# Sums of squares and the scale's sums moved to TensorE in the first stage of a hybrid state-space block

## The chip, the cores and the metric

One Trainium2 chip with 8 cores in two dies of four. All cores run the same program on their own part of the tokens, and no core waits for another. The metric is the device time of the slowest core in microseconds. An execution that is profiled gives a span (first to last instruction) for every core and a trace of each engine: TensorE (PE for matmuls, PEld for weight loads), VectorE (DVE), ScalarE (ACT), GpSimd (POOL) and SyncE (SP, which only issues loads here).

## The reference

One layer, SEQ = 2048 tokens of D = 1024 channels, batch 1:

```
mod = silu(c) @ w_ada + b_ada ; sh1, sc1, gt1, sh2, sc2, gt2 = split(mod, 6)
h   = rms_norm(x, g_norm_mix) * (1 + sc1) + sh1
u, p = split(h @ w_in)                       # 512 + 512 columns
y   = gelu(s5_mixer(u, ...))                 # diagonal complex SSM, 32 groups x 16 channels, 64 states
val, gate = split(y @ w_glu + b_glu) ; y_ssm = val * sigmoid(gate)
y_pool = multiscale_pool(p, ...)             # trailing windows 2, 4, 8, 16
x   = x + gt1 * (concat(y_ssm, y_pool) @ w_out)
h   = rms_norm(x, g_norm_ffn) * (1 + sc2) + sh2
v, g = split(h @ w_up) ; g = causal_dwconv(g)
x   = x + gt2 * ((silu(g) * v) @ w_down)
out = rms_norm(x, g_norm_final)
rms_norm(x, g) = x * rsqrt(mean(x*x over channels) + 1e-6) * g
```

## The kernel before

Each core owns 256 tokens, but its state at their start depends on all earlier ones, so it projects a window of 2048 tokens to `u` (and only its own 256 and a few before them to `p`). The window is 16 tiles of 128 tokens. Everything is worked out in pairs of a rounded high and a low part: `x_h` + `x_l`, `wu_h` + `wu_l`, three products for each.

The order of all engines is written out by hand, with semaphores between them; within an engine nothing overtakes.

**Start.** SyncE loads `cols` (small vectors), `c` spread over all partitions (`csl`), eight tiles of `w_ada` for the scale, the first `x_raw`, the four parts of `wu_raw`, then the rest in a fixed order. VectorE multiplies each of the eight `ada` tiles by silu(c) and sums it into a column (`scale_sums`), makes `a1` = (1 + sc1) * g (`scale_in`), and ScalarE scales the weights to `wu_h` (`wu_hi`), VectorE the rest to `wu_l`.

**Projection.** For tile n ScalarE rounds `x_raw` to `x_h` (`x_high`), VectorE subtracts to `x_l` (`x_low`), and TensorE runs `u_tile(n)`: 16 passes with `x_h` and 8 with `x_l`, 512 columns each, into bank n % 6. The norm isn't applied before but behind the product: `u_out(n)` on VectorE multiplies each token's row by its inverse root mean square and adds the bias. For that ScalarE squares and sums each token row (`squares(n)`), for which the same tokens are loaded a second time, rows on partitions (`xr` into `x_row`, two buffers, each next load issued by ScalarE). `window_start` and `window_end` turn the sums of 4, 4 and 8 tiles into inverse roots, with a square root on ScalarE and a Newton step. The sums of shift (`shift_sums`, weights `w_adr`, in four column groups of 32), the bias (`u_bias`: 8 products with the column of `b1` spread over 128 outputs) and the norm of the core's own 280 tokens (`own_norm`: 8 products with ones) run on TensorE between the tiles.

**Tables.** VectorE makes the angles (`prep_angles`), an exponential (`prep_powers`), the tables `lc`, `ls` (`prep_tables`), weights for eight steps, and a base of 32 powers (`base_levels`); then 16 rounds of `powers_parts` and `powers_sum` into `t_buf` (three buffers), each transposed by TensorE (`flip_powers`) in the tiles 11 to 15 (`ROUNDS`) and copied to `e` by ScalarE (`e_copy`). The input maps `it` (`in_step` 0 to 7) stand between the rounds. `behind` says what follows which round.

**Own tokens.** `own_normed`, `own_scaled`, `own_high`, `own_low` make the pair `hp`; `pool_in` projects them (four banks' worth of 24 products of 280 columns) after tile 10, with `pool_out` on ScalarE.

After tile 15 TensorE multiplies `u` with `e` (L1438) and the rest of the kernel follows: start state (`st_red`), scan, output, GLU, output projection, and the gated MLP, whose 22 blocks are two thirds of the time and aren't touched.

Of the kernel before, what the change touches and what calls it, by code (L numbers as in the profile page):

```python
# [24 lines left out]
P = 128  # L25
CORES = 8
D = 1024
# [96 lines left out]
def build(nc, I):  # L124
# [27 lines left out]
    tbase, tbase2 = (at(n, 6 + 4 * i, [P, G, BASE]) for i, n in enumerate(("tbase", "tbase2")))  # L152
    lc, ls = (at(n, 15 + 2.375 * i, [P, NM, G]) for i, n in enumerate(("lc", "ls")))
# [7 lines left out]
    def col(name, i=0, n=1):  # L161
# [8 lines left out]
    xr = [at(f"x_row{i}", 93.25 + 4 * i, [P, D]) for i in range(2)]  # L170
# [4 lines left out]
    csl = at("c_silu", 135.25, [P, D])  # L175
# [10 lines left out]
    tbase_tmp = [at(f"tbase_tmp{i}", o, [P, G, BASE // 2]) for i, o in enumerate((137.3125, 148.25))]  # L186
# [57 lines left out]
    ld_csl = [sem(f"ld_csl{i}") for i in range(2)]  # L244
    ld_wu = [sem(f"ld_wu{i}") for i in range(4)]
    ld_x = [sem(f"ld_x{i}") for i in range(2)]
    ld_xr = [sem(f"ld_xr{i}") for i in range(2)]
# [8 lines left out]
    x_hi, x_lo, u_mm, u_ev, bias_mm, sq_row, root_in, root = (sem(n) for n in (  # L256
        "x_hi", "x_lo", "u_mm", "u_ev", "bias_mm", "sq_row", "root_in", "root"))
# [36 lines left out]
    ROUNDS = {11: range(0, 3), 12: range(3, 6), 13: range(6, 9), 14: range(9, 12), 15: range(12, 16)}  # L294
# [24 lines left out]
    def _(sp):  # L319
        sp.dma_start(cols[:], I["cols"]).then_inc(ld_cols, 16)  # L320
        sp.dma_start(csl[:], I["c"].to_broadcast([P, D])).then_inc(ld_csl[0], 16)

        def load_ada(i):
# [3 lines left out]
            src = I["w_ada"][0, i] if i < KD else I["w_adr"][0, i - KD]  # L327
# [12 lines left out]
        def load_mac(n):  # L340
# [8 lines left out]
            src = I["w_ada"][1, n - 3 * KD] if n >= 3 * KD else I["w_adr"][1 + n // KD, n % KD]  # L349
# [8 lines left out]
        load_x(2)  # L358
        for i in range(KD, KD + 2):
            load_ada(i)  # L360
        load_x(3)
        for i in range(KD + 2, KD + 6):
            load_ada(i)
        load_x(4)
        for n in range(2):
            sp.dma_start(xr[n][:], I["xr"][:, n, :]).then_inc(ld_xr[n], 16)
        for i in range(KD + 6, 2 * KD):
            load_ada(i)
        load_x(5)
        sp.dma_start(xo[:], I["xo"]).then_inc(ld_xo, 16)  # L370
        load_x(6)

        sp.wait_ge(ada_sc, KD)
        sp.wait_ge(ada_sh, KD)
        load_x(7)
        for u in range(U_GLU):
            load_unit(u)
        for n in range(8, 12):
            load_x(n)
# [7 lines left out]
        for n in range(13, NTILE):  # L387
            load_x(n)
# [46 lines left out]
    def _(act):  # L435
# [100 lines left out]
        for n in range(NTILE):  # L536
            if n >= 2:
                x_high(n)
# [1197 lines left out]
```

## Time and profile before

| | |
|---|---|
| median of 3 runs | 548.12 us (544.61 to 550.6) |
| the profiled execution | 549.4 us |
| its span, slowest core (core 2) | 547.7 us |
| spans of the 8 cores | 536.6 to 547.7 us |
| TensorE busy, whole span | 465.0 us (85%) |
| VectorE busy | 353.0 us (64%) |
| ScalarE busy | 215.5 us (39%) |
| GpSimd busy | 84.6 us (15%) |
| mean granted TensorE clock, core 2 | 0.902 |
| read from HBM | 91.89 MB |

The granted clock is a share of full speed, 2.4 GHz. Busy times of one engine can be added; a busy TensorE may still run slowly. "Idle before" in a row is time in which the engine stood still just ahead of the instruction, and the name behind it is what ended that time.

### The profile page before, as it was taken

What the parts mean: (1) busy time and instruction counts of PE and PEld (TensorE: products, weight loads), DVE (VectorE), ACT (ScalarE), POOL (GpSimd) and SP (SyncE); (2) the same over time, 40 slices, a digit from 0 to 9 for tenths busy, and PEclk for the clock granted to TensorE, in tenths of its full rate; (3) what the DMA queues carried; (4) which work ended last, traced back from release to release, by engine and by line L of the source; (5) the groups of instructions that cost most, each with busy time, mean ns of one, the idle gap of its engine ahead of it and who ended that gap; (6) DMA issues with size and microseconds to landing.
All of it is one profiled execution on the core that took longest, in us unless ns stands there. A gap on an engine that the chain in (4) does not pass through costs nothing.

```text
span 547.7 us, 9507 instructions; the slowest of 8 cores (536.6 to 547.7 us)
## 1 busy us (share of the span) xinstructions
PE 465.0 (85%) x3176; PEld 405.4 (74%) x3176; DVE 353.0 (64%) x738; ACT 215.5 (39%) x340; POOL 84.6 (15%) x85
## 2 busy tenths in 40 slices
PE   0099996794798998869898993899999999999994
PEld 0077675584676896248766792899999999999993
DVE  2688854894999588763310116678788776676753
ACT  1234528833233205002741334443444434444343
POOL 2000000000000498500843562000000000000000
PEclk9999999897888888758687997899999999999995
DMA  7999894483011407734949632067676665665402
GB/s 237 319 287 294 266 270 153 115 205 147 35 39 38 117 1 207 246 60 118 357 129 344 244 121 100 1 238 274 224 264 232 231 192 166 190 197 180 156 1 77
DMA packets 31023, 96.83 MB, mean 177 GB/s; under 512 B 7104, under 2 KB 8256, under 8 KB 30464
## 3 DMA queue, kind: packets, MB, share of 16 engines
q1 hardware_dynamic: 28384, 88.36, 50.6%
q10 hardware_dynamic: 2592, 7.87, 4.7%
q8 instruction: 26, 0.43, 0.3%
q14 instruction: 21, 0.17, 0.1%
HBM read 91.89 MB, written 1.05 MB: 170 GB/s over the span
## 4 chain that ended last, share of the span: by engine, by line
PE 53%; DVE 15%; DMA 13%; issue 7%; SPq 5%; ACT 5%; DVEq 1%; ACTq 0%
PE bank L1639 12%; PE bank L1299 10%; PE bank L1300 10%; PE bank L1301 10%; DMA x_row<-xr 5%; DMA mod_raw<-w_adr 4%; SPq L410 4%; DMA wu_raw<-wu 3%; PE bank L1438 3%; PE bank L1309 2%; ACT x_row L445 1%; DVE t_tmp L980 1%; DVE t_buf L985 1%; DVE scratch L823 1%; DVE t_buf L977 1%
## 5 line engine op out<-in xcount | busy, mean ns | idle before, releaser
L467 ACT CAST w_h<-w_raw 128x1024 fp32r<-128x1024 f32 x82 | 84.6, 1048 | 65.8 <-PE bank L1301 48.9
L1299 PE MATMUL bank<-h_h,w_h 128*128 128x258 f32 (+1 forms) x352 | 100.5, 285 | 8.2 <-DVE h_l L1243 8.2
L1301 PE MATMUL bank<-h_h,w_l 128*128 128x258 f32 (+1 forms) x352 | 100.2, 285 | 0.0
L1300 PE MATMUL bank<-h_l,w_h 128*128 128x258 f32 (+1 forms) x352 | 100.1, 284 | 0.0
L992 DVE TENSOR_TENSOR w_l<-w_raw,w_h 128x1024 fp32r<-128x1024 f32 x66 | 79.6, 1221 | 18.4 <-ACT w_h L467 18.4
L1299 PEld LDWEIGHTS bank<-h_h,w_h 128*128 128x128 f32 x352 | 67.9, 193 | 8.6 <-issue 8.6
L1300 PEld LDWEIGHTS bank<-h_l,w_h 128*128 128x128 f32 x352 | 68.0, 193 | 0.0
L1301 PEld LDWEIGHTS bank<-h_h,w_l 128*128 128x128 f32 x352 | 67.6, 192 | 0.0
L1367 PE MATMUL bank<-wu_h,x_h 128*128 128x512 f32 x120 | 51.5, 430 | 5.6 <-ACT x_h L440 5.6
L1639 PE MATMUL bank<-hid_h,w_h 128*128 128x256 f32 x176 | 49.8, 283 | 2.4 <-DVE w_l L992 2.4
L1639 PE MATMUL bank<-hid_h,w_l 128*128 128x256 f32 x176 | 49.8, 283 | 0.0
L1639 PE MATMUL bank<-hid_l,w_h 128*128 128x256 f32 x176 | 49.8, 283 | 0.0
L1368 PE MATMUL bank<-wu_l,x_h 128*128 128x512 f32 x120 | 49.5, 413 | 0.0
L709 POOL TENSOR_TENSOR w_l<-w_raw,w_h 128x1024 fp32r<-128x1024 f32 x16 | 37.9, 2375 | 44.1 <-ACT w_h L467 44.0
L1639 PEld LDWEIGHTS bank<-hid_h,w_h 128*128 128x128 f32 x176 | 33.7, 191 | 2.6 <-issue 2.6
L1367 PEld LDWEIGHTS bank<-wu_h,x_h 128*128 128x128 f32 x120 | 24.3, 203 | 13.2 <-issue 8.7
L1372 PE MATMUL bank<-wu_h,x_l 128*128 128x512 f32 x120 | 32.8, 410 | 1.5 <-DVE x_l L894 1.5
L1639 PEld LDWEIGHTS bank<-hid_h,w_l 128*128 128x128 f32 x176 | 33.7, 192 | 0.0
L1639 PEld LDWEIGHTS bank<-hid_l,w_h 128*128 128x128 f32 x176 | 33.7, 191 | 0.0
L726 POOL TENSOR_TENSOR cl<-c_in,x 128x512 f32<-128x512 f32 x4 | 4.2, 1055 | 181.1 <-PE bank L1410 181.1
L1372 PEld LDWEIGHTS bank<-wu_h,x_l 128*128 128x128 f32 x120 | 23.1, 198 | 6.6 <-issue 2.3
L1368 PEld LDWEIGHTS bank<-wu_l,x_h 128*128 128x128 f32 x120 | 24.4, 203 | 4.8 <-issue 0.2
(303 smaller groups left out, 915.3 us busy)
## 6 DMA issues: line engine op xcount, KB each, us to landing
w_raw<-units SPq DMA_DIRECT2D x82, 512.0 KB, 4.8
mod_raw<-w_adr SPq DMA_DIRECT2D x24, 512.0 KB, 9.3
x_raw<-xu SPq DMA_DIRECT2D x16, 512.0 KB, 7.5
x_row<-xr ACTq DMA_DIRECT2D x14, 512.0 KB, 6.6
ada<-w_ada SPq DMA_DIRECT2D x8, 512.0 KB, 10.8
ada<-w_adr SPq DMA_DIRECT2D x8, 512.0 KB, 9.2
mod_raw<-w_ada SPq DMA_DIRECT2D x8, 512.0 KB, 5.3
x_own<-xo SPq DMA_DIRECT2D x2, 1120.0 KB, 12.0
```

What stands on the lines that cost most here:

```text
L410: sp.dma_start(tm[s * H:(s + 1) * H, gs, s * H:], kern[rows, :, 0:P - s * H]).then_inc(ld_tm[q], 16)
L467: A.copy(wh[u % NH][:], raw[u % NR][:]).then_inc(ring_hi, 1)
L709: TT(wl[u % NH][:], raw[u % NR][:], wh[u % NH][:].bitcast(F32), ALU.subtract).then_inc(ring_lo_p, 1)
L992: TT(wl[u % NH][:], raw[u % NR][:], wh[u % NH][:].bitcast(F32), ALU.subtract).then_inc(ring_lo_d, 1)
L1299: T.matmul(out, sh, mh, start=first, stop=False)
L1300: T.matmul(out, sh, ml, start=False, stop=False)
L1301: return T.matmul(out, sl, mh, start=False, stop=last)
L1367: T.matmul(ps[n % 6][:], xh[n % 2][:, k], wuh[:, k], start=k == 0, stop=False)
L1368: T.matmul(ps[n % 6][:], xh[n % 2][:, k], wul[:, k], start=False, stop=False)
L1372: last = T.matmul(ps[n % 6][:], xl[n % 2][:, k], wuh[:, k], start=False, stop=k == KD - 1)
L1438: last = T.matmul(ps[r % 4][:, g % 4 * P:(g % 4 + 1) * P], ee[:, h, g, :], us[:, h, g, :], start=h == 0, stop=h == 1)
L1639: last = T.matmul(o, s[u % NH][:, ks], m[j % 2][:], start=j == 0 and k % 2 == 0 and n == 0, stop=j == NF - 1 and n == 2, skip_group_check= ...
```

## The change

- The token rows `xr` and all their loads are gone. `squares(n)` on ScalarE now squares `x_raw` of the tile (channels on partitions) in two halves into `sq_x`, TensorE sums the eight blocks with ones into four column groups (`sum_rows`), ScalarE copies these rows out (`rows_out`), and one more product with ones makes the column of sums by token (`sum_column`). All of it is inside `u_tile`, after the third and the seventh pair of passes. The next load of `x_raw` waits for both halves of the squares.
- The scale's sums run on TensorE in column groups with rows of `w_adr` (`scale_sums`, `scale_columns`); `csl` and its load are gone.
- The bias and the own norm use column groups of 32 and a second product that spreads the sum (`bias_rows`, `bias_spread`, `own_norm`, `own_spread`).
- VectorE starts with `prep_steps`, `prep_angles` and the powers while the first loads run; the scale, `weights_low` and `x_low(1)` stand inside the exponential. The base, its levels and the input maps come earlier; the windows are 4, 4, 4, 2 and 2 tiles.
- `pool_in` follows tile 9 instead of 10, the flips begin in tile 10; bank 5 holds the sums, so `u` cycles over five banks from tile 6 on. `b_in` is loaded ahead of `x_raw` 9 and later, `c_in` after the last sums. `x_own` has a buffer of its own.

```diff
-    ROUNDS = {11: range(0, 3), 12: range(3, 6), 13: range(6, 9), 14: range(9, 12), 15: range(12, 16)}
+    ROUNDS = {10: range(0, 2), 11: range(2, 4), 12: range(4, 7), 13: range(7, 10), 14: range(10, 13), 15: range(13, 16)}
+    U_BANK = (0, 1, 2, 3, 4, 6) + tuple((n - 6) % 5 for n in range(6, NTILE))
...
         def load_x(n):
             if n >= 2:
                 sp.wait_ge(x_lo, n - 1)
+                sp.wait_ge(sq_hi, 2 * n - 2)
...
         sp.wait_ge(own_full, KD)
         for i in range(2):
             sp.dma_start(b_in[i][:], I["ssm"][:, i]).then_inc(ld_b, 16)
-        load_x(12)
+        for n in range(9, NTILE):
+            load_x(n)
+
+        sp.wait_ge(sq_mm, 2 * NTILE)
         for i in range(2):
             sp.dma_start(c_in[i][:], I["ssm"][:, 2 + i]).then_inc(ld_c, 16)
...
         def squares(n):
-            act.wait_ge(ld_xr[n % 2], 16 * (n // 2 + 1))
-            A.activation(xr[n % 2][:], xr[n % 2][:], ACT.Square, accum_out=stat[:, 0, n:n + 1]).then_inc(sq_row, 1)
-            if n + 2 < NTILE:
-                act.wait_ge(sq_row, n + 1)
-                A.dma_start(xr[n % 2][:], I["xr"][:, n + 2, :]).then_inc(ld_xr[n % 2], 16)
+            for h in range(2):
+                if n:
+                    act.wait_ge(sq_mm, 2 * n + h - 1)
+                A.activation(sq_x[h][:], xraw[n % 2][:, KD // 2 * h:KD // 2 * (h + 1)], ACT.Square).then_inc(sq_hi, 1)
+
+        def rows_out(n):
+            act.wait_ge(sq_mm, 2 * n + 2)
+            if n >= 2:
+                act.wait_ge(sq_row, n - 1)
...
+            A.copy(sum_row[n % 2][:, 0:P + n], ps[SUM_BANK][:, 0:P + n]).then_inc(sq_ev, 1)
...
+        for n in range(2, NTILE):
+            x_high(n)
...
+            squares(n)
...
+            rows_out(n)
+            if n == 4:
+                power_tables()
+                weight_tables()
+            if n == 5:
+                bias_out()
+                own_squares()
             if n == 7:
                 unit_high(0)
                 unit_high(1)
...
+                own_scaled(range(4))
             if n == 8:
...
                 own_high(0)
                 own_scaled(range(4, KD))
                 own_high(1)
+                unit_high(2)
+                unit_high(3)
...
+        prep_powers([nothing] * 8 + [scale_in, nothing, weights_low, lambda: x_low(1)])
...
+        x_low(7)
+        own_normed()
+        unit_low(0)
+        unit_low(1)
+        own_low(0)
+        x_low(8)
+        unit_low(2)
+        unit_low(3)
+        own_low(1)
         window_start(4, 8)
+        dve.wait_ge(tab_ready, 2)
+        dve.wait_ge(ld_b, 32)
+        in_step(0)
+        in_step(1)
+        window_end(4, 8, 3)
         u_out(4)
         u_out(5)
         x_low(9)
...
+        def sum_rows(n):
+            for h in range(2):
+                pe.wait_ge(sq_hi, 2 * n + h + 1)
+                if n and h == 0:
+                    pe.wait_ge(sq_ev, n)
+                for q in range(4):
+                    last = T.matmul(ps[SUM_BANK][32 * q:32 * (q + 1), 0:P], ones[:, 0:32], sq_x[h][:, q], start=h == 0, stop=h == 1,
+                                    skip_group_check=True)
+                last.then_inc(sq_mm, 1)
+
+        def sum_column(n):
+            pe.wait_ge(sq_ev, n + 1)
+            T.matmul(ps[SUM_BANK][:, P + n:P + n + 1], sum_row[n % 2][:, 0:P], ones[:, 0:1], start=True, stop=True,
+                     skip_group_check=True).then_inc(sq_row, 1)
...
+            between = {2: [(sum_rows, n)], 6: [(sum_column, n)]}
+            if n == 4:
+                between[4] = [(shift_columns,)]
+            if n == 5:
+                between[3], between[KD + 2] = [(bias_rows,)], [(bias_spread,)]
+            if n == 6:
+                between[4] = [(own_spread,)]
+            u_tile(n, between)
...
             if n == 5:
                 own_norm()
-            if n == 10:
+            if n == 9:
                 pool_in()
```

## Rows read from the trace of the kernel before

**Rows 1.** Busy time by stage, core 2: TensorE, weight loads, VectorE, ScalarE, GpSimd; clock, DMA share, GB/s.
```profile
26.00:60.00 34.00, 33.95 (x147) 23.63 (x148) 28.78 (x61) 13.70 (x20) 0.00 (x0) 1.00 0.96 300
60.00:100.00 40.00, 35.72 (x135) 26.02 (x134) 24.26 (x53) 22.98 (x36) 0.00 (x0) 0.96 0.67 206
100.00:130.00 30.00, 20.50 (x108) 16.80 (x106) 22.50 (x47) 15.93 (x24) 0.00 (x0) 0.95 0.67 194
130.00:187.00 57.00, 48.97 (x233) 40.91 (x234) 51.68 (x94) 19.05 (x43) 1.03 (x2) 0.80 0.16 40
```

**Rows 2.** Groups of instructions, 26 to 187 us: count, busy us, mean ns, idle before, releaser.
```profile
L894 DVE TENSOR_TENSOR x_l<-x_raw,x_h 128x1024 fp32r<-128x1024 f32 x15 | 18.3, 1222 | 11.5 <-ACT x_h L440 10.8 <-DVE scratch L818 0.2 <-DVE lc L883 0.2
L445 ACT ACTIVATE x_row<-x_row 128x1024 f32<-128x1024 f32 x16 | 16.9, 1057 | 26.6 <-DMA x_row<-xr 25.0 <-ACT x_row L445 1.5
L440 ACT CAST x_h<-x_raw 128x1024 fp32r<-128x1024 f32 x15 | 15.7, 1045 | 13.9 <-PE bank L1347 5.4 <-PE bank L1372 4.4 <-DMA x_raw<-xu 3.4
L1012 DVE TENSOR_TENSOR it<-it,it_tmp 128x512 f32<-128x512 f32 x8 | 5.5, 689 | 0.0
```

**Rows 3.** Timeline of ScalarE and VectorE: start us, length, line, tiles, idle before, releaser.
```profile
25.18 5.14 ACT L487 ACTIVATE wu_h<-wu_raw,a 128x512 fp32r<-128x512 f32 x8 [1.84 <-DMA wu_raw<-wu]
32.64 0.17 DVE L851 COPY y<-cols 128x32 f32<-128x32 f32 x1
41.07 0.78 DVE L866 TENSOR_TENSOR scratch<-x,cols 128x608 f32<-128x608 f32 x1
47.81 0.79 DVE L875 TENSOR_TENSOR scratch<-x,cols 128x608 f32<-128x608 f32 x1 [0.38 <-ACT cs L519]
55.83 3.48 DVE L823 SCALAR_TENSOR_TENSOR scratch<-scratch,scratch 128x608 f32<-128x608 f32 x4
```

**Rows 4.** Loads: us from issue to landing, of cols and of x_raw.
```profile
cols<-cols SPq DMA_DIRECT2D x1, 198.5 KB, 2.8
DMA to landing us min/median/max: 3.4/7.5/19.5
```

**Rows 5.** Timeline of TensorE, 36 to 80 us: tiles 2 and 3, shift, bias, own norm.
```profile
36.48 0.39 PE L1367 MATMUL bank<-wu_h,x_h 128*128 128x512 f32 x1
41.92 0.39 PE L1367 MATMUL bank<-wu_h,x_h 128*128 128x512 f32 x1
47.45 1.92 PE L1309 MATMUL bank<-ada,c_columns 128*32 128x512 f32 x16
64.47 7.03 PE L1381 MATMUL bank<-wu_raw,b 128*128 128x512 f32 x16
75.91 3.93 PE L1387 MATMUL bank<-own_sq,ones 128*128 128x280 f32 x16
```

**Rows 6.** Timeline of ScalarE and VectorE, 89 to 107 us: tables and own tokens.
```profile
89.10 0.39 ACT L523 COPY x<-lc 64x256 f32<-64x256 f32 x1
89.86 1.90 DVE L831 RECIPROCAL own_row<-own_row 128x280 f32<-128x280 f32 x1
97.52 2.49 DVE L937 TENSOR_TENSOR own_f<-x_own,own_row 128x2240 f32<-128x2240 f32 x1 [0.17 <-DVE own_row L840]
104.34 2.15 ACT L506 ACTIVATE own_f<-own_f,b,a 128x280 f32<-128x280 f32 x4
```

**Rows 7.** Timeline of TensorE, 116 to 139 us: start, hole and end of the pool projection.
```profile
116.95 0.29 PE L1299 MATMUL bank<-hp_h,w_h 128*128 128x280 f32 x1
...
130.72 0.57 PE L1299 MATMUL bank<-hp_h,w_h 128*128 128x280 f32 x1 [7.43 <-ACT pt L514]
...
138.49 0.43 PE L1367 MATMUL bank<-wu_h,x_h 128*128 128x512 f32 x1
138.75 0.43 PE L1368 MATMUL bank<-wu_l,x_h 128*128 128x512 f32 x1
```

**Rows 8.** Timeline, 186 to 190 us: TensorE's first product with e, VectorE's first reduction.
```profile
186.90 17.32 PE L1438 MATMUL bank<-u,e 128*128 128x128 f32 x128 [1.08 <-ACT e L475]
189.40 0.29 DVE L1133 SCALAR_TENSOR_TENSOR u<-bank,it 128x128 f32<-128x128 f32 x1 [3.25 <-PE bank L1438]
```

More of the change, by code:

```diff
@@ L460, in own_squares, with own_rows, bias_row, bias_out @@
             act.wait_ge(ada_sh, KD)
-            A.activation(own_sq[:], xo[:], ACT.Square).then_inc(own_sqr, 1)
+            A.activation(own_sq[:], xo1[:], ACT.Square).then_inc(own_sqr, 1)
+        def own_rows():
+            act.wait_ge(own_mm, 1)
+            A.copy(orow[3][:], ps[7][:, 0:PT]).then_inc(own_ev, 1)
+        def bias_row():
+            act.wait_ge(bias_mm, 1)
+            A.copy(part_row[0][:], ps[7][:]).then_inc(bias_ev, 1)
+        def bias_out():
+            act.wait_ge(bias_mm, 2)
+            A.mul(bias[:], ps[7][:], 1.0 / 32).then_inc(bias_ready, 1)
         def unit_high(u):
@@ L477, in e_copy, with sines @@
             last.then_inc(e_ev, 1)
-        act.wait_ge(ld_csl[0], 16)
-        A.activation(csl[:], csl[:], ACT.Silu).then_inc(c_ready, 1)
+        def sines():
+            act.wait_ge(ang_ready, 1)
+            A.activation(sn[:], scr[0][:], ACT.Sin).then_inc(sin_ready, 1)
+            A.activation(cs[:], scr[0][:], ACT.Sin, scale=0.5).then_inc(sin_ready, 1)
         act.wait_ge(ld_cols, 16)
         A.activation(csc[:], col("c", 0, KD), ACT.Silu).then_inc(csc_ready, 1)
+        act.wait_ge(consts, 1)
+        A.activation(orow[0][:, 0:1], ones[:, 0:1], ACT.Sin)
+        sines()
+        act.wait_ge(ada_sc, KD)
+        A.copy(part_row[0][:], ps[SCALE_BANK][:]).then_inc(scale_ev, 1)
         x_high(0)
+        squares(0)
         act.wait_ge(a1_ready, 1)
@@ L1077, in _ @@
         u_out(7)
-        own_low(0)
-        unit_low(0)
+        for i in range(2, 5):
+            in_step(i)
         x_low(10)
-        unit_low(1)
-        own_low(1)
-        unit_low(2)
-        unit_low(3)
-        x_low(11)
-        base_levels(range(4, 5))
-        window_start(8, 16)
+        for i in range(5, CH):
+            in_step(i)
         for t in tb:
@@ L1107, in _ @@
             parts = ahead
-            for work, n in behind.get(r, ()):
-                work(n)
+            for work, *n in behind.get(r, ()):
+                work(*n)
         def rotations(lev, tmp):
@@ L1122, in rotations @@
             L(TT(es[:, :, dst], es[:, :, dst], t2, ALU.add))
-        u_out(NTILE - 1)
+        window_start(14, 16)
+        window_end(14, 16, 6)
+        u_out(14)
+        u_out(15)
         dve.wait_ge(it_ready, CH)
@@ L1348, in first_tile, with u_tile @@
             last.then_inc(u_mm, 1)
-        def u_tile(n, between=None):
+        def u_tile(n, between):
             rounds = list(ROUNDS.get(n, ()))
@@ L1360, in u_tile @@
             if n >= 6:
-                pe.wait_ge(u_ev, n - 5)
+                pe.wait_ge(u_ev, n - 5 if n <= 10 else n - 4)
+            o = ps[U_BANK[n]][:]
             for k in range(KD):
-                if between and k == 2:
-                    between()
                 if n == 1:
                     pe.wait_ge(wu_lo, k + 1)
-                T.matmul(ps[n % 6][:], xh[n % 2][:, k], wuh[:, k], start=k == 0, stop=False)
-                T.matmul(ps[n % 6][:], xh[n % 2][:, k], wul[:, k], start=False, stop=False)
+                T.matmul(o, xh[n % 2][:, k], wuh[:, k], start=k == 0, stop=False)
+                T.matmul(o, xh[n % 2][:, k], wul[:, k], start=False, stop=False)
+                for work, *a in between.get(k, ()):
+                    work(*a)
                 flips(k)
```

277 lines of the change are left out of this document (143 added, 134 removed).

## Prediction

> **What bounds it now.** I read the spans and clocks of the cores first, then busy time by stage, then the waits and line groups between 26 and 187 us (all 16 projection tiles lie there), and then the timeline of each engine in that stretch, which is the only place where the order of the queues can be seen. The profile is of core 2, the slowest: 547.7 us of span in an execution of 549.4 us, so 1.7 us lie outside the span.
>
> From 26 to 100 us TensorE is nearly always busy at a granted clock of 0.96 to 1.00, from 130 to 187 it is VectorE that is full (51.7 of 57 us) at a TensorE clock of 0.80 [rows 1]. So the stage has two halves. In the first, tile after tile takes 5.44 us of TensorE (24 passes, 0.227 us apart) [rows 5], with holes where ScalarE comes late with the rounded copy: it stands behind the squares of the token rows, and these waited 26.6 us in all, 25.0 of them for their own loads [rows 2]. The worst of these holes is on TensorE at 123 to 130.7, in the middle of `pool_in`: 7.43 us until `pool_out` has run behind four squares [rows 7]. In the second half the powers, the input maps, `x_low` and `u_out` fill VectorE, and TensorE waits for `t_buf`. Everything after 186.9, when the matmuls of `e` begin, follows in fixed order; 360 us are left there that the diff touches only through when they start. A gain has to come out of 26.05 to 186.90.
>
> **The start: nothing.** The first `wu_h` began at 25.18, released by the load of `wu_raw` after 1.84 us of waiting [rows 3]. Without `c_silu` (0.5 MB) that load can be some 1.5 us earlier. But the scale is now handed on in the ninth step of the exponential, so VectorE decides. It can begin when `cols`, the first load of all, has landed: 2.8 from an issue that ends near 1.4 [rows 4], so about 4.2. From there `prep_steps` 7.2 (41.07 − 32.64, less one `x_low`), `prep_angles` 5.1 (47.81 − 41.07, less an `x_low` and 0.4 of waiting), the powers up to step nine 7.7 (55.83 − 47.81 + 0.9, less an `x_low`) [rows 3]: 24.2, and the scale at 24.6. The scale's sums on TensorE end some 3 us after the last load of `ada`, near 23, and stay under this cover; were it gone, they would cost up to 1 us. `wu_h` starts at 24.8 and tile 0 ends about 36.5, as before. `weights_low` is 1.6 us later than before, and TensorE asks for it only in its last eight passes; nothing.
>
> **What each tile pays.** `sum_rows` is eight fp32 products of 128 columns in four column groups. No row has just this. The nearest is `shift_sums`, with the same groups: 16 passes of 512 columns in 1.92 us [rows 5], where the bias, as many passes of 512 columns one after another, took 7.03 [rows 5]. So the groups overlap fully, with about 0.2 for getting in and out. A quarter of the columns makes 0.43 + 0.2 = 0.64. `sum_column` is two passes that are all weight load, 0.26. I take 0.9 a tile. The lower bound is 0.5 (no cost of switching, the column under other work), the upper 1.9 (no overlap: a quarter of the bias is 1.7, and the column 0.2). The Trainium skill (TensorEngine Tiling (Array Packing), Key Properties) says that changing the tiling mode drains TensorE, which this change does 32 times more; the row of `shift_sums` has both switches in its 0.2 us. By that row the drains are in my 0.9 already; by a full drain of one pass each way they would be 0.4.
>
> Given back: the bias, 7.03 before, is 1.93 + 0.96 now (same overlap, then one full product), and the own norm, 3.93 before, is 1.1 + 0.5.
>
> **Walk to tile 9.** Tiles 1 to 4 at 6.35, `shift_sums` twice 1.95 and `shift_columns` 1.1: tile 5 starts at 66.95. In tile 4 ScalarE has the eight table copies (0.42 each, so 3.4) [rows 6] ahead of `x_high(5)`, then a table load and the root; `squares(5)` ends at 69.2 and `sum_rows(5)`, ready at 68.3, waits 0.9. `own_squares` now stands behind `bias_out`, and TensorE waits for it: 1.8. Tile 6 starts at 80.0, where before it started at 79.5: the sums have eaten what the bias gave. Tile 6 ends at 86.85, tile 7 at 93.2, without the 2.3 us hole of before.
>
> Then the own rows are late. Spread at 83.4, reciprocal 1.90, root, Newton step 2.0, `x_low(7)` 1.2, `own_normed` 2.49: 91.8. ScalarE scales four columns (2.15) and only then takes `x_high(8)` [rows 2, 6]: tile 8 starts at 95.1, a hole of 1.9. `x_low(8)` stands behind `own_low(0)`: 1.4 more; tile 8 ends at 102.8. Now `own_scaled`, `own_high(1)` and two `unit_high` fill ScalarE until 103.6, and SyncE issues `b_in` and `x_raw` of tile 9 only once `own_full` is 8, at about 101. With 0.5 MB of `b_in` ahead I take 4.3 us to land (shortest 3.4, median 7.5 for this load [rows 4]): tile 9 starts at 107.1, a hole of 4.3. Behind it `x_low(9)` waits for two units, `own_low(1)`, two input maps (five and three instructions of 0.69, begun 0.6 apart) [rows 2], the window and two `u_out`: until 115.1, where TensorE was ready at 111.6. That is 3.4. Tile 9 ends at 116.9. These holes are together 13.7 us.
>
> **From the pool on.** `pool_in` is 96 passes of 280 columns; at the pitch of the tiles that is 11.9 us, I take 12.3, and `pool_out` is no longer behind squares that wait for loads: the 7.43 is gone [rows 7]. It ends at 129.2, tile 10 with two flips (four products of 128 columns, 0.43 each) at 136.4. Before, tile 10 and the pool were done at 138.49 [rows 7]. Two microseconds ahead, no more.
>
> The rest is where the theory earns something. With six of the eight input maps done earlier, VectorE needs 1.6 × 14 rounds + 4.6 for four `x_low` + 4.2 for six `u_out` + 3.5 for windows and edge, 35 us from 133 on. TensorE needs 7.2 for tile 11 and 7.64 for each of tiles 12 to 15, 37.8 us at full clock. So TensorE is the bound there, and its clock counts as it didn't before. Passes lay 0.26 apart at 138.5 to 138.75 against 0.227 at 36 [rows 5, 7], a factor of 1.16: 43.8 us, and the last flip is at 180.2. The last copy of `e` and two `u_out` behind the late window take 1.5: `e` begins at 181.7 instead of 186.9 [rows 8].
>
> `c_in` is now loaded after the last sums, some 6 us before the end of tile 15, and the swapped copy of `it` behind it. VectorE wants that copy 2.5 us after `e` begins [rows 8]; alone on the queues it should be there. If not, 0 to 3 us. GpSimd's maps may start 5 us later, under VectorE's 17 us of `st_red`.
>
> **Sum.** 186.9 − 181.7 = 5.2: 549.4 − 5.2 = 544.2 by the profiled execution. That lies 1.3 above the median of the runs, so I predict 543.0.
>
> **Rivals.**
> 1. *The holes at tiles 8 and 9 aren't there.* The loads land after 3.4 instead of 4.3, ScalarE's small copies are short, and the clock from 130 on stays nearer 1.0, as the stage before it had. Each hole rests on a chain of ten instructions that I placed to within a microsecond. Without half of them, and with the last tiles at a factor of 1.05, 7 + 4 us more: 532 to 540. Against it: two of the four holes are in the order of the queues.
> 2. *No change.* The 5.2 us is the difference of two long sums. 1.2 a tile instead of 0.9 takes it all back, and so does the swapped copy of `it` at 3 us with a load of tile 9 at its median of 7.5. 547 to 552.
> 3. *Slower: the column groups don't overlap at 128 columns.* Then `sum_rows` costs 1.7 and a tile 1.9 to 2.0, 16 more microseconds, of which the holes hide perhaps 4: 544.2 + 12 = 556. It takes over from 0.33 more a tile; from 0.65 more it is slower by 1%. Against it: the row of 1.92.
> 4. *Slower: the clock falls early.* The holes that kept TensorE's share down before 130 are partly filled; if the granted clock were 0.80 from tile 1 on, as it was after 130, ten tiles and the pool (67 us) would take 11 us more, some of it in the holes: 552 to 555. The rows speak against it: with a full TensorE from 26 to 60 the clock was 1.00 [rows 1]. The Trainium skill (TensorE: Matmul & The Clock Gate, Part 1: The HAM clock gate) states a limiter that takes a die to 13/16 of the clock within some microseconds of a third core with dense matmuls; by that rule this rival would be the rule of the stage, and the trace agrees only after 130, with its 0.80.
>
> **Chances.** The forecast (540 to 547) 0.40, rival 1 0.28, rival 2 0.20, rivals 3 and 4 0.12 together. A measurement of this kernel can tell about 1% from no change, 542.6 to 553.6. Below lie rival 1 and nearly half of the forecast, 0.47; between them the rest of the forecast and rival 2, 0.42; above, 0.11. The range leaves out a little of rival 1 and the slower two: 534.5 to 552.
>
> **What would show it.** Right: ScalarE waits for no `x_row`; `sum_rows` lies at 0.6 and `sum_column` at 0.26; tile 6 starts at 80; holes before tile 9 and before its low passes of about 4 and 3 us; `pool_in` in one piece of 12 to 13 us; the second half with a full TensorE and VectorE below 95%; `e` begins near 182. Wrong: 16 passes of `sum_rows` in over 1 us; a clock under 0.9 before 100; no hole at tile 9; `st_red` waiting for a load; or VectorE still full in the last five tiles.

## The result, and the profile after

| | before | after |
|---|---|---|
| median of the runs, us | 548.73 (544.61 to 550.6, 4 runs) | 541.83 (539.74 to 572.1, 4 runs) |
| ratio, 95% interval | 1 | 0.987 (0.983 to 0.991) |
| the profiled execution, us | 549.4 | 541.9 |
| its span, slowest core, us | 547.7 (core 2) | 540.3 (core 1) |
| granted clock, all cores | 0.900 to 0.945 | 0.932 to 0.947 |
| first product with `e` starts, us | 186.90 | 181.45 |
| from there to the end of the span, us | 360.8 | 358.9 |
| read from HBM, MB | 91.89 | 82.98 |

The change is worth 1.3%. Executions in which one die ran at a markedly lower clock, such as the one of 572.1 us, count in the medians of this table (without it 541.75) but are left out of the ratio and of all times below.

Busy time by stage, changed kernel, core 1. The columns are those of [rows 1]:

```profile
26.00:60.00 34.00, 34.00 (x193) 22.65 (x186) 22.60 (x55) 13.16 (x23) 0.00 (x0) 0.88 0.81 263
60.00:100.00 40.00, 35.51 (x240) 24.82 (x241) 23.36 (x40) 23.06 (x41) 0.00 (x0) 1.00 0.26 80
100.00:130.00 30.00, 20.87 (x130) 17.55 (x129) 25.40 (x40) 10.83 (x18) 0.00 (x0) 0.89 0.34 85
130.00:181.00 51.00, 49.94 (x344) 39.72 (x342) 41.67 (x85) 25.94 (x59) 0.91 (x1) 1.00 0.23 62
```

In the last stage the engines have changed places. VectorE, full before with 51.7 of 57 us [rows 1], is busy 41.7 of 51, and TensorE 49.9 of 51, at a granted clock of 1.00 where it was 0.80. From 60 to 100 the DMA engines are busy 0.26 of the time instead of 0.67. Where TensorE still stands idle is 60 to 130.

The groups of 26 to 187 us, same core, same columns as [rows 2]:

```profile
L929 DVE TENSOR_TENSOR x_l<-x_raw,x_h 128x1024 fp32r<-128x1024 f32 x16 | 19.6, 1223 | 8.7 <-ACT x_h L449 7.9 <-DVE stat L881 0.2 <-DVE scratch L864 0.2
L456 ACT ACTIVATE sq_x<-x_raw 128x512 f32<-128x512 f32 x30 | 17.2, 623 | 0.0
L449 ACT CAST x_h<-x_raw 128x1024 fp32r<-128x1024 f32 x15 | 15.7, 1049 | 6.4 <-DMA x_raw<-xu 6.0 <-ACT y L578 0.2 <-issue 0.2
L1385 PE MATMUL bank<-sq_x,ones 128*32 128x128 f32 x248 | 10.7, 286 | 0.3 <-ACT sq_x L456 0.3
L1497 PE MATMUL bank<-ident,t_buf 128*128 128x128 f32 x64 | 9.6, 272 | 0.0
```

ScalarE's squares cost as much as before (17.2 us against 16.9 in [rows 2]) but wait for nothing, where they had waited 26.6 us. The flips (L1497) wait for nothing either. Of ScalarE's waits for loads one is left: 6.0 us for an `x_raw`. That is tile 9.

SyncE's issues ahead of tile 9, from its timeline (start, length, line, tiles):

```profile
102.64 0.80 SPq L390 DMA_DIRECT2D b_in<-ssm  x2
103.59 0.80 SPq L340 DMA_DIRECT2D x_raw<-xu  x2
```

ScalarE's timeline, the high half of tile 9 (in brackets the idle time before it and what ended it):

```profile
111.69 1.04 ACT L449 CAST x_h<-x_raw 128x1024 fp32r<-128x1024 f32 x1 [6.03 <-DMA x_raw<-xu]
```

TensorE's timeline, tiles 8 and 9 and the start of the pool:

```profile
96.85 0.47 PE L1438 MATMUL bank<-wu_h,x_h 128*128 128x512 f32 x1 [2.46 <-ACT x_h L449]
103.22 2.08 PE L1445 MATMUL bank<-wu_h,x_l 128*128 128x512 f32 x8 [1.43 <-DVE x_l L929]
112.99 0.76 PE L1438 MATMUL bank<-wu_h,x_h 128*128 128x512 f32 x1 [7.70 <-ACT x_h L449]
113.56 0.63 PE L1439 MATMUL bank<-wu_l,x_h 128*128 128x512 f32 x1
115.82 0.77 PE L1385 MATMUL bank<-sq_x,ones 128*32 128x128 f32 x16
120.99 0.29 PE L1332 MATMUL bank<-hp_h,w_h 128*128 128x280 f32 x1
```

The load is issued at 103.6 and lets ScalarE go at 111.7. TensorE stands for 7.7 us, and its first passes afterwards lie 0.43 us apart instead of 0.23, until the sums at 115.8. The granted clock of 113.0 to 115.6 is 0.50, the 1.2 GHz level; from 116.5 on it is 1.00. Tile 9 takes 8.0 us where its neighbours take 6.6. The pool then starts at 120.99 and runs to 133.34 in one piece, without the 7.43 us of [rows 7].

### The profile page after: what moved, and what is told of

Same layout as the page of the kernel before. It is cut to its first block, busy times and chain, and to the rows that moved or that the text cites. A ratio compares the mean times of both kernels' runs of the same rounds, so it can differ in the third digit from the quotient of the medians.

```text
span 540.3 us, 10309 instructions; the slowest of 8 cores (528.0 to 540.3 us)
## 1 busy us (share of the span) xinstructions
PE 472.7 (87%) x3510; PEld 400.7 (74%) x3510; DVE 347.2 (64%) x731; ACT 218.8 (40%) x363; POOL 84.3 (16%) x85
## 3 DMA queue, kind: packets, MB, share of 16 engines
HBM read 82.98 MB, written 1.05 MB: 155 GB/s over the span
## 4 chain that ended last, share of the span: by engine, by line
PE 67%; DVE 13%; issue 5%; DMA 5%; SPq 4%; ACT 4%; DVEq 1%; ACTq 0%
PE bank L1737 12%; PE bank L1332 10%; PE bank L1334 10%; PE bank L1333 10%; PE bank L1438 4%; SPq L419 4%; PE bank L1439 4%; PE bank L1445 3%; PE bank L1536 3%; PE bank L1342 2%; DMA mod_raw<-w_adr 2%; PE bank L1385 2%; DMA x_raw<-xu 1%; DMA w_raw<-units 1%; PE bank L1413 1%
## 5 line engine op out<-in xcount | busy, mean ns | idle before, releaser
L1439 PE MATMUL bank<-wu_l,x_h 128*128 128x512 f32 x120 | 47.9, 400 | 0.0
L1438 PEld LDWEIGHTS bank<-wu_h,x_h 128*128 128x128 f32 x120 | 23.0, 191 | 20.2 <-issue 16.9
L1445 PEld LDWEIGHTS bank<-wu_h,x_l 128*128 128x128 f32 x120 | 21.9, 188 | 6.8 <-issue 2.5
L1439 PEld LDWEIGHTS bank<-wu_l,x_h 128*128 128x128 f32 x120 | 23.1, 192 | 3.2
```

The source lines that it names most:

```text
L1438: T.matmul(o, xh[n % 2][:, k], wuh[:, k], start=k == 0, stop=False)
L1439: T.matmul(o, xh[n % 2][:, k], wul[:, k], start=False, stop=False)
L1445: last = T.matmul(o, xl[n % 2][:, k], wuh[:, k], start=False, stop=k == KD - 1)
```

## The experiments

Each ratio is against the kernel before on the same chip. By it, the changed kernel stands at 0.987.

### Is the clock of 0.80 the kernel's?

My sum put tiles 11 to 15 at a factor of 1.16, from the clock in [rows 1] and the passes in [rows 7]. The changed kernel had 1.00 there on all eight cores. So the kernel before was profiled a second time, unchanged.

> The kernel before, unchanged, in a second profiled execution, for the clock. In the first one the granted clock of 130 to 187 us was 0.76 to 0.82 on six cores and 0.91 to 0.93 on two, and the changed kernel and three variants of it showed 1.00 there on every core. Theory A (the 0.80 belonged to that one execution, not to the kernel; VectorE, busy 51.7 of 57 us, is what sets the length of this stage): at least six cores are granted 0.90 or more in 130 to 187 us, TensorE is busy less in it (under 48 us instead of 49) and waits more for t_buf, VectorE stays at 51 to 52 us, and the time is still 545 to 551. Rival B (the clock belongs to what this kernel does): 0.76 to 0.82 on most cores again.

It took 548.13 us. Busy time of 130 to 187 us, same columns as [rows 1], cores 0 and 6:

```profile
130.00:187.00 57.00, 46.27 (x233) 38.13 (x234) 51.66 (x94) 19.91 (x43) 1.11 (x2) 0.90 0.15 40
...
130.00:187.00 57.00, 45.55 (x232) 37.16 (x232) 51.29 (x94) 19.04 (x41) 0.00 (x0) 0.91 0.14 39
```

The clock is 0.90 to 0.93 on every core, not 0.76 to 0.82 on six of them. VectorE's 51.3 to 51.7 us haven't moved, nor has the time. The first product with `e` starts at 186.9 in the mean of the eight cores in the first profile and at 187.0 in the second; within the first, core 4 at a clock of 0.93 began it at 186.96 and core 2 at 0.80 at 186.90. So while VectorE holds this stage, TensorE's clock only changes how long TensorE waits for `t_buf`. Theory A: the 0.80 isn't always there, and it cost nothing at this place. It was no single accident either. On another chip four executions of the kernel before had a mean clock over the whole span of 0.89 to 0.91 on six to eight cores, like the first profile, and took 547.7 to 550.3 us. Whether the chip or the execution decides is open. The changed kernel was profiled again too:

> The changed kernel, unchanged, beside the next kernel on one chip and in a second profiled execution. Theory A (its stage of the tiles is held by TensorE at the full clock): 541 to 543 us, a granted clock of 0.97 to 1.00 on every core in 130 to 181 us, and the hole of about 7.7 us ahead of tile 9 again. Rival B (the full clock there was luck of one execution, as 0.80 in the kernel before was): 0.80 to 0.93 on some cores in this stage, and tiles 12 to 15 take more than the 7.9 us of the first execution.

It took 540.5 and 539.9 us. The clock was 1.00 on all cores in 130 to 181 us, and the hole ahead of tile 9 was 6.34 us on core 2 and 7.07 on core 7, a little shorter than 7.7. Theory A again.

### What do the loads of the token rows cost?

```diff
-            act.wait_ge(ld_xr[n % 2], 16 * (n // 2 + 1))
-            A.activation(xr[n % 2][:], xr[n % 2][:], ACT.Square, accum_out=stat[:, 0, n:n + 1]).then_inc(sq_row, 1)
-            if n + 2 < NTILE:
-                act.wait_ge(sq_row, n + 1)
-                A.dma_start(xr[n % 2][:], I["xr"][:, n + 2, :]).then_inc(ld_xr[n % 2], 16)
+            if n == 0:
+                act.wait_ge(ld_xr[0], 16)
+                act.wait_ge(ld_xr[1], 16)
+            else:
+                act.wait_ge(sq_row, n)
+            A.activation(xr[1][:], xr[0][:], ACT.Square, accum_out=stat[:, 0, n:n + 1]).then_inc(sq_row, 1)
```

> The kernel before with one thing taken away: the token rows are loaded for tiles 0 and 1 alone, and ScalarE's squares of every later tile read the first of them again, so the norm's row sums are those of tile 0 for all tiles and the output is wrong by that; every computing instruction stays, only 14 loads and the waits on them go. Theory A (the waits on the row loads on ScalarE opened the holes ahead of tiles and ahead of the pool): the hole of 7.43 us ahead of the pool goes, pool and tile 9 end 7 to 10 us earlier; but the stage after it is held by VectorE (51.7 of 57 us busy), so only part arrives at the end: 4 to 9 us faster than before, 540 to 545. Rival B (ScalarE only waits there because it has time; TensorE is held by its own work): under 2 us faster, 546 to 549.

This kernel leaves out 14 of the 16 row loads with their issues on ScalarE, so its norms and its output are wrong, but each square, product and copy is still done. It took 532.00 us (531.07 to 533.86), ratio 0.970 (0.967 to 0.973): 17 us faster than before, about twice the most that I expected, and 10 faster than the changed kernel, which does the sums. The groups of 26 to 187 us, core 2:

```profile
L895 DVE TENSOR_TENSOR x_l<-x_raw,x_h 128x1024 fp32r<-128x1024 f32 x16 | 19.5, 1220 | 2.2 <-ACT x_h L440 1.5 <-DVE y L864 0.2 <-DVE scratch L819 0.2
L449 ACT ACTIVATE x_row<-x_row 128x1024 f32<-128x1024 f32 x16 | 17.0, 1060 | 4.6 <-DMA x_row<-xr 3.5 <-issue 0.2
```

And its TensorE, from the timeline: the pool's first pass, the one long wait, the first product with `e`:

```profile
108.04 0.29 PE L1300 MATMUL bank<-hp_h,w_h 128*128 128x280 f32 x1
133.50 1.09 PE L1411 MATMUL bank<-ident,t_buf 128*128 128x128 f32 x4 [6.55 <-DVE t_buf L986]
170.31 3.92 PE L1439 MATMUL bank<-u,e 128*128 128x128 f32 x33 [1.08 <-ACT e L476]
```

Three things are to be seen. The pool starts at 108.04 instead of 116.95 [rows 7] and has no hole, so TensorE has its 16 us. VectorE is ahead as well: it waited 10.8 us for `x_h` [rows 2] and now waits 1.5, and it is VectorE that holds the last tiles. And TensorE still waits 10.7 us for `t_buf` in them, 6.55 at once. In this kernel I had seen the loads only as TensorE's holes. They were VectorE's too.

### What do the sums on TensorE cost, and do the column groups matter?

```diff
-                    last = T.matmul(ps[SUM_BANK][32 * q:32 * (q + 1), 0:P], ones[:, 0:32], sq_x[h][:, q], start=h == 0, stop=h == 1,
+                    last = T.matmul(ps[SUM_BANK][:, 0:P], ones[:], sq_x[h][:, q], start=h == 0 and q == 0, stop=h == 1 and q == 3,
                                     skip_group_check=True)
```

All 128 rows now hold the whole sum, so the divisor on VectorE is changed from 32 to 128 copies with it.

> The changed kernel, but each of the 8 sum products of a pass pair writes all 128 output rows with the full matrix of ones instead of 32 rows in its own column group; the sums stay exact. Theory A (the column groups run side by side: 16 products take 0.64 us): the sum takes 8 x 0.14 to 16 x 0.11 us = 1.1 to 1.8 us a tile instead of 0.64, so 0.5 to 1.1 us more on each of 16 tiles, 8 to 17 us slower than the changed kernel where TensorE is what sets the end, 549 to 558. Rival B (the groups do not overlap much, the 1.16 to 1.2 us that a tile's sums cost are the switches of shape between passes): without the switches the passes stand 0.23 us apart again instead of 0.32 to 0.34, and the change is under 3 us either way, 539 to 545.

556.03 us (555.72 to 557.12), ratio 1.012 (1.006 to 1.017): 14 us slower than the changed kernel. TensorE's timeline in tile 10, without the groups (core 4):

```profile
142.37 0.39 PE L1439 MATMUL bank<-wu_l,x_h 128*128 128x512 f32 x1
142.60 1.95 PE L1385 MATMUL bank<-sq_x,ones 128*128 128x128 f32 x16
144.30 0.48 PE L1438 MATMUL bank<-wu_h,x_h 128*128 128x512 f32 x1
144.62 0.40 PE L1439 MATMUL bank<-wu_l,x_h 128*128 128x512 f32 x1
```

And in tile 2 of the changed kernel, core 1, with them:

```profile
42.87 0.39 PE L1438 MATMUL bank<-wu_h,x_h 128*128 128x512 f32 x1
...
44.00 0.39 PE L1439 MATMUL bank<-wu_l,x_h 128*128 128x512 f32 x1
44.32 0.64 PE L1385 MATMUL bank<-sq_x,ones 128*32 128x128 f32 x16
44.90 0.50 PE L1438 MATMUL bank<-wu_h,x_h 128*128 128x512 f32 x1
45.24 0.40 PE L1439 MATMUL bank<-wu_l,x_h 128*128 128x512 f32 x1
...
46.87 0.28 PE L1392 MATMUL bank<-ones,sum_row 128*128 128x1 f32 x2
47.01 0.47 PE L1438 MATMUL bank<-wu_h,x_h 128*128 128x512 f32 x1
47.33 0.40 PE L1439 MATMUL bank<-wu_l,x_h 128*128 128x512 f32 x1
...
49.47 1.06 PE L1342 MATMUL bank<-ada,c_columns 128*32 128x512 f32 x8
```

Without groups the 16 passes take 1.70 us from start to next start. With them they take 0.58, and 0.09 more go by ahead of them (0.32 from the pass before instead of 0.23). That is 1.03 a tile, 16.5 for 16 tiles, of which 14 reach the end: in this kernel a microsecond of TensorE in the tiles is worth nearly one at the end. Rival B is out.

The same rows price a tile. 42.87 to 49.47 is 6.60, and tile 1, from its timeline, 6.64 (36.23 to 42.87), where 24 passes alone took 5.44 [rows 5]: 1.16 to 1.20, not my 0.9. It consists of 0.58 for the passes, 0.14 for `sum_column`, 0.09 ahead of the groups, 0.11 and 0.09 behind each of the two kinds of sums (0.34 and 0.32 to the next pass), and some 0.15 in a pitch of 0.23 to 0.24. Entering the groups costs 0.09 and leaving them only 0.02 more than leaving a full product of 128 columns (0.34 against 0.32). The Trainium skill (TensorEngine Tiling (Array Packing), Key Properties) says that a change of tiling mode drains the engine; the trace agrees in kind, with 0.11 us a tile for it.

### What do the early tables bring?

In short: on VectorE `scale_in`, `weights_low` and `x_low(1)` go ahead again of steps, angles and powers, and on ScalarE the sines go behind the high half of tile 3.

```diff
-        prep_powers([nothing] * 8 + [scale_in, nothing, weights_low, lambda: x_low(1)])
...
+        scale_in()
+        weights_low()
+        x_low(1)
+        prep_steps()
...
+        prep_powers([nothing, nothing, lambda: x_low(4)])
```

> The changed kernel with one part undone: on VectorE the power tables, steps and angles are no longer worked out during the first loads but behind the scale and the weights' low half, between the low halves of the first tiles, and ScalarE's sines come behind the high half of tile 3. Theory A (making them early takes some 15 us of VectorE off the stage of the tiles, which this engine would otherwise hold): the window of tiles 0 to 3 and all behind it comes 8 to 15 us later on VectorE, TensorE waits for u or t_buf, and the end is 4 to 10 us later than the changed kernel, 546 to 552. Rival B (VectorE has slack in 26 to 100 us, where it is busy some 46 of 74 us): the tables fit there, and the end moves by less than 2 us, 540 to 543.5.

553.75 us (551.41 to 553.92), ratio 1.008 (1.005 to 1.011): 12 us slower than the changed kernel, beyond both theories. ScalarE's timeline, core 0, the first table copy:

```profile
68.03 0.41 ACT L565 COPY x<-lc 64x256 f32<-64x256 f32 x1 [7.05 <-DVE lc L923]
```

TensorE's timeline, the start of tile 5:

```profile
74.96 0.77 PE L1440 MATMUL bank<-wu_h,x_h 128*128 128x512 f32 x1 [8.76 <-ACT x_h L449]
```

The largest loss in view is one of order. The eight table copies stand on ScalarE between tile 4 and tile 5; they wait 7.05 us for `lc`, and 2.20 more for the weights, with `x_high(5)` queued behind them, and TensorE stands for 8.76. So most of this loss seems to be one of this arrangement of the copies. A kernel that also moved them wasn't tried, so what VectorE's own lateness costs isn't shown.

### Whose hole is it at tile 9?

First the issue alone, then VectorE's order too (in the second, `x_low(9)`, `window_end(4, 8, 3)`, `u_out(4)` and `u_out(5)` go ahead of `in_step(0)`):

```diff
-        sp.wait_ge(own_full, KD)
+        sp.wait_ge(own_raw, 1)
```

> The changed kernel, but SyncE issues the two in-step loads and x_raw 9 to 15 as soon as own_raw is there, some 10 us earlier (in the changed kernel they are issued at 102.6 and 103.6 us, and x_raw of tile 9 lands 8.1 us later). Theory A (the hole of 7.7 us before tile 9 is the late issue of that load): the hole falls to under 2 us, but VectorE's low half of tile 9, queued behind the two in-steps, is then late for the low passes, a hole of 3 to 5 us in the tile's middle; net 2 to 3.5 us faster than the changed kernel, about 539. Rival B (the load is slow because of what shares the queues, not because it is issued late): x_raw of tile 9 lands when it did, the hole stays above 6 us, no change, 541 to 542.

> As e1_early_issue, and on VectorE the low half of tile 9, the second end of window and the u products 4 and 5 stand ahead of in-steps 0 and 1 instead of behind them. Theory A: both holes around tile 9 go, tile 9 ends near 113.5 us instead of 121.0, and since from there on TensorE has each input ready, the end comes some 6 to 7 us earlier: 534 to 536. Rival B (something later, as the c loads or the pool's input on VectorE, catches the gain, or TensorE's granted clock falls once it runs through without a pause): tile 9 ends early but the end comes under 3 us earlier, 539 or more, and a new hole before the pool or a granted clock under 0.9 in 120 to 175 us shows it.

The first: 542.97 us, ratio 0.987 (0.981 to 0.993), no gain. The second: 537.7 and 539.2 us, 2 to 4 less than the changed kernel, from two executions only, too few for an interval. TensorE's timeline in the first (core 2), the first two passes of tile 8 and then the waits of tile 9:

```profile
94.93 0.77 PE L1438 MATMUL bank<-wu_h,x_h 128*128 128x512 f32 x1 [2.46 <-ACT x_h L449]
95.49 0.63 PE L1439 MATMUL bank<-wu_l,x_h 128*128 128x512 f32 x1
...
106.50 0.47 PE L1438 MATMUL bank<-wu_h,x_h 128*128 128x512 f32 x1 [1.58 <-ACT x_h L449]
109.48 0.84 PE L1385 MATMUL bank<-sq_x,ones 128*32 128x128 f32 x16 [1.35 <-ACT sq_x L456]
117.05 3.75 PE L1445 MATMUL bank<-wu_h,x_l 128*128 128x512 f32 x8 [4.00 <-DVE x_l L929]
```

In the second (core 0), the waits of tile 9 and the start of the pool:

```profile
107.33 0.47 PE L1438 MATMUL bank<-wu_h,x_h 128*128 128x512 f32 x1 [1.57 <-ACT x_h L449]
110.31 0.84 PE L1385 MATMUL bank<-sq_x,ones 128*32 128x128 f32 x16 [1.35 <-ACT sq_x L456]
115.57 0.29 PE L1332 MATMUL bank<-hp_h,w_h 128*128 128x280 f32 x1
```

The 7.70 became 1.58 + 1.35 + 4.00 = 6.93. The cause is the one named, and taking it away alone brings nothing, because the second wait was already standing behind the first: `x_low(9)` behind the input maps, the hole of my prediction that the changed kernel doesn't show. And eight low passes take 3.75 us instead of 2.0, at a granted clock of 0.50 behind their 4 us hole. With both gone the pool starts 5.4 us earlier than in the changed kernel, and 2 to 4 reach the end. I had expected 6 to 7.

### How far does it go?

The third kernel adds to the second one ScalarE's order: the scaling of own rows 0 to 3 behind the squares of tile 8, weights 2 and 3 behind tile 9's high half, tile 9's squares ahead of the root, `own_squares` ahead of the bias copy. On VectorE `x_low(8)` goes ahead of `own_low(0)`. The fourth issues tile 9's load ahead of `b_in`, and on VectorE puts `window_end(4, 8, 3)`, `u_out(4)` and `u_out(5)` ahead of the low halves of weights 2 and 3:

```diff
+        load_x(9)
         sp.wait_ge(own_raw, 1)
         for i in range(2):
             sp.dma_start(b_in[i][:], I["ssm"][:, i]).then_inc(ld_b, 16)
-        for n in range(9, NTILE):
+        for n in range(10, NTILE):
```

> The changed kernel with the early issue and VectorE's order of e2_low_first (which measured 537.7 and 539.2 us), and three more moves: on ScalarE the scaling of own rows 0 to 3 stands behind the squares of tile 8 instead of ahead of tile 8's high half, weights 2 and 3 of the first unit are rounded behind tile 9's high half instead of ahead of it, and tile 9's squares stand ahead of the window's root; own_squares stands ahead of the bias copy; on VectorE the low half of tile 8 stands ahead of own_low. Theory A (each hole of TensorE in 60 to 112 us is ScalarE's or VectorE's order): holes of 1.75 (own norm), 2.46 and 1.43 (tile 8), 1.57 and 1.35 (tile 9) us, 8.6 in all, shrink to under 3, the pool starts near 110 us, and the end comes at 531 to 534. Rival B (VectorE becomes the bound behind the pool: the in-steps and flips are not earlier when the tiles are): the pool starts early but TensorE waits for t_buf from 125 us on, and the end is 536 to 539.

> As e6_best (534.2 to 539.1 us), and x_raw of tile 9 is issued ahead of the two in-step loads, as soon as tile 7's squares are done, and on VectorE the second end of window and u products 4 and 5 stand ahead of the low halves of weights 2 and 3. Theory A (x_raw of tile 9 took 8.1 us to land in two kernels because the two in-step loads stood ahead of it in the same queue): alone it is issued near 88 us, lands 3.5 to 5 us later, the hole of 2.98 us ahead of tile 9 goes, and with it that of 2.04 us ahead of the pool; the end comes 3 to 5 us earlier than e6_best, 531 to 534. Rival B (8.1 us is what such a load takes at that time, whatever is ahead of it): it lands near 96 us all the same, the hole only shrinks to 1 us or so by the earlier issue, and the gain at the end is 1 to 2 us; or VectorE, with the in-steps later, is then what holds the flips, and TensorE waits for t_buf for more than 3 us behind 120 us.

The third: 537.06 us (534.16 to 539.05), ratio 0.978 (0.973 to 0.982). The fourth: 532.0, 534.1 and 539.1 us, ratio 0.973 (0.962 to 0.984), and 0.974 (0.971 to 0.978) in a second measurement on another chip. Beside it on its own chip the changed kernel took 539.9 and 540.5. In the fourth kernel's execution of 539.1 us core 4 had a mean clock of 0.900 and a span of 537.5 us, against 521.4 and 522.4 in the other two at 0.957 and 0.953. The kernel before showed no such loss at 0.90. That is one execution, without a profile, but it fits a stage that TensorE now holds. The holes left on TensorE from 60 to 112 us, but for one of 0.29 in each, third kernel, core 6:

```profile
101.60 0.76 PE L1440 MATMUL bank<-wu_h,x_h 128*128 128x512 f32 x1 [2.98 <-ACT x_h L449]
111.70 0.37 PE L1334 MATMUL bank<-hp_h,w_h 128*128 128x280 f32 x1 [2.04 <-DVE u L957]
```

Fourth kernel, core 6:

```profile
100.52 0.47 PE L1442 MATMUL bank<-wu_h,x_h 128*128 128x512 f32 x1 [1.37 <-ACT x_h L450]
```

The holes at the own norm (1.75) and at tile 8 (2.46 and 1.43) were the order, and are gone. The load of `x_raw`, us from issue to landing (shortest, median, longest), in the changed kernel (core 1), for tiles 9 and 10, issued at 103.6 and 104.1:

```profile
DMA to landing us min/median/max: 8.0/8.4/8.8
```

In the kernel with the early issue (core 2), for that of tile 9, and then in the fourth kernel (core 6):

```profile
DMA to landing us min/median/max: 5.7/5.7/5.7
...
DMA to landing us min/median/max: 3.4/3.4/3.4
```

With the two `b_in` ahead in SyncE's queue tile 9's load took 5.7 to 8.0 us in five profiles (changed kernel 8.0 and 6.6, early issue 5.7, second kernel 6.1, third 8.0), without them 3.4 and 3.5 in two: theory A. The moment isn't what differs: the third kernel issues it at 92.2, the fourth at 89.4. How much the two cost differs by 2.3 us from profile to profile, and that isn't explained. The hole of 2.04 ahead of the pool, a wait for `u`, went with VectorE's order or with the load; the two weren't taken apart. The fourth kernel's pool starts at 107.11, 13.9 us before the changed kernel's, yet `e` begins only 7.8 us earlier (173.65). Rival B has a share in that: TensorE now waits 3.66 us for `t_buf` at 127.97. And VectorE's first reduction, which wants the swapped copy of `it`, waits 5.04 us for it. In the last pair the first half of the copy is issued ahead of `c_in`, and beside it the fourth kernel runs unchanged:

> As e7_tile9_alone (fast at 532.0 and 534.1 us), and on SyncE the first half of the swapped copy of the input maps is issued ahead of the two loads of c_in instead of behind them. In e7_tile9_alone VectorE stood 5.04 us before its first reduction, until that copy had landed, 10.5 us after its issue at the longest. Theory A (these loads stand in the way of each other, as b_in and x_raw did): the copy lands some 2 us earlier, the first reduction starts 2.5 us behind the first product with e, and the end comes 1.5 to 2.5 us earlier, while GpSimd's maps start later under cover. Rival B (the copy is slow by itself, 16 KB to a partition row across halves, or GpSimd's maps are now late for the start state): no change or up to 2 us slower.

> The kernel of e7_tile9_alone unchanged, as the neighbour of e8_swap_first on one chip and for a profile on another one: 531.5 to 534.5 us, the hole of tile 9 at 1 to 2 us, x_raw of tile 9 landing within 5 us, and the first reduction waiting about 5 us for the swapped copy again.

VectorE's first reduction with the copy moved (core 6):

```profile
174.29 0.29 DVE L1170 SCALAR_TENSOR_TENSOR u<-bank,it 128x128 f32<-128x128 f32 x1 [2.39 <-PE bank L1540]
```

Not moved (core 3):

```profile
178.17 0.29 DVE L1170 SCALAR_TENSOR_TENSOR u<-bank,it 128x128 f32<-128x128 f32 x1 [4.56 <-DMA it_swapped<-it]
```

The copy lands in 4.3 to 6.2 us instead of 7.8 to 10.0, and the reduction starts 3.9 us earlier on the one of these two cores than on the other. But 1.7 of that is the core: `e` itself began at 172.15 on the one and at 173.86 on the other. Counted from `e`, the reduction comes 2.13 to 2.14 us later on all eight cores with the copy moved, and 2.18 to 4.31 without, 2.94 in the mean. So the late copy cost 2.2 us on one core and 0.8 in the mean. TensorE's next long stop, for the `t_mat` loads, ends no earlier (220.6 in the mean with the copy moved, 220.3 without), and the time is the same: ratio 0.975 (0.973 to 0.978) against 0.974 (0.971 to 0.978). The theory was right on the load and wrong on the gain, which had been read from one core's wait. All kernels took over 1% more time on that chip (the kernel before 555.3 to 557.4), so its microseconds aren't compared with the others.

## Why the prediction came near, and where it was wrong

The forecast was 543.0 and the measurement 541.83. Of its steps the start, the holes of the order and the pool held. The place where `e` begins (181.7, measured 181.45) came out of two misses of 4 us and more with opposite signs: the pool started 4.1 us late, and from its end to `e` it took 48.1 us instead of 52.5. That the number came near is luck in this part.

- **The start.** Scale at 24.6, measured 24.79; tile 0 until 36.5, measured 36.23. Making the tables meanwhile costs nothing at the start. That making them late would cost 12 us, much of it through ScalarE's copies, wasn't in my sum as a part of its own.
- **The price of a tile, a mis-sized term.** I took 0.9; it is 1.16 to 1.20. `sum_rows` itself is right (0.64 long). What I left out is what stands in the main passes around it: 0.09 to 0.11 us at each of three edges, and a slightly wider pitch. By the end of tile 7 this made 94.39 of 93.2, and with a longer hole tile 8 started at 96.85 instead of 95.1. Rival 2 had this price, and "no change" with it; it fell only because the clock gave back as much.
- **Holes of the order.** Own norm 1.8, measured 1.75; low passes of tile 8 1.4, measured 1.43; tile 8 1.9, measured 2.46. A queue walked instruction by instruction with durations of the trace gave these three holes to within 0.6 us.
- **Tile 9, a wrong term inside a right sum.** I took 4.3 us for the load, from a row whose median was 7.5 [rows 4]; it took 8.0. A figure near the shortest case was a poor choice for a load with two others ahead of it. The hole of 3.4 behind it didn't open, since `x_low(9)` had time meanwhile. That 4.3 + 3.4 is the measured 7.70 is chance. The early issue showed both: with the first taken away the second came, at 4.00. Not foreseen were the passes at a clock of 0.50 behind such a hole, 1.4 us. Tile 9 ended at 120.99, not 116.9.
- **The pool.** In one piece in 12.35 us, forecast 12.3. The 7.43 is gone, as forecast.
- **The last tiles: the step that failed.** "Its clock counts as it didn't before": that TensorE would bound this stage was right (49.9 of 51 us, flips waiting for nothing), but the factor of 1.16 was read from an execution with a low clock and carried over to another kernel. The 0.80 isn't always there; the second profile has 0.90 to 0.93 on every core, and the changed kernel 1.00 in both of its profiles. Tiles 12 to 15 take 7.9 each instead of 7.64 × 1.16 = 8.9. This was worth more than 4 us and covers up the loss at tile 9. Rival 4 took the same row further and fell with it. One of its signs, a clock under 0.9 before 100 us, is there by the letter: 0.88 in 26 to 60. It comes from 0.50 in 26 to 34 us, in tile 0, behind which it is 1.00; and tile 0 took no longer than in the kernel before. By the rule of the Trainium skill named there (TensorE: Matmul & The Clock Gate, Part 1: a die at 13/16 once a third core is dense) this stage should have been at 0.81; eight dense cores had 1.00 in both profiles of the changed kernel. The trace doesn't agree here.
- **Behind `e`.** I left 360.8 us untouched; it was 358.9 on the slowest core. In the second profile of the kernel before it was 358.5 on the slowest core (546.5 − 188.04) and 350.4 to 359.2 over the eight, so these 2 us are within what cores differ by, and what they are stays open. `c_in` cost nothing on seven of the eight cores, as forecast: the first reduction came 2.5 to 2.7 us behind `e`. On core 3 it came 5.1 behind, waiting for the swapped copy.

**Where the gain went.** Taking the loads away is worth 17 us alone. The sums put back 16 times 1.16 to 1.20, some 19 us of TensorE, of which most counts, by the slope of the kernel without groups. The early tables (12 us, in this arrangement of the copies) and the cheaper bias and own norm pay for that, and the waits at own norm, tile 8 and tile 9 (1.75 + 2.46 + 1.43 + 7.70 = 13.3) take their part. These don't simply add: each was measured with the others in place. That the 13.3 is order and not work is shown by the fourth kernel, which does the same work with 1.4 of it left, some 6 us faster than the changed one on the same chip (534.1 against 540.2), though 3.66 us of waiting for `t_buf` opened in it.

## What to carry to other kernels

A clock read from one execution may be absent from the next: look at all its cores, and where they differ profile the kernel once more before a sum rests on it. The same holds for a wait read from one core: here the swapped copy was late by 2.2 us on the core that was shown and by 0.8 in the mean of eight. A wait that is taken away is replaced by the one queued behind it, so walk all queues at that point and move them together; here the first edit alone brought nothing and the set of them about 1.3%. And price work put between matmuls by the gap it leaves in the matmuls around it, not by its own length.

## What the hardware showed that was not expected

- Behind a hole of 7.7 us TensorE's passes of 512 columns lay 0.43 us apart for 2.8 us, behind one of 4.0 us eight passes took 3.75 us; behind 2.46 us ahead of tile 8 they lay 0.23 apart in the changed kernel (96.85), but 0.43 in the kernel with the early issue (94.93, length 0.77). In these rows a long hole costs again as it ends, and one of 2.5 us sometimes does.
- The same 512 KB load took 3.4 and 3.5 us alone and 5.7 to 8.0 us with two loads of 256 KB ahead of it in its queue. In the changed kernel's case of 8.0 us the load of tile 10 was issued right behind it, and the DMA engines were busy 0.71 of 103 to 112 us; the 0.34 of 100 to 130 us hides that. The swapped copy went from 7.8 to 10.0 down to 4.3 to 6.2 us when two such loads no longer stood ahead of its first half.
- Sixteen fp32 passes of 128 columns in four column groups take 0.58 us from start to next start, one after another 1.70: a factor of 2.9.
- Cores of one execution can differ in clock by 0.17 over a whole stage (0.76 to 0.93 in 130 to 187 us of the first profile) with no effect on the time, where another engine holds the stage.
